# Layer-norm roots of the last eight chunks on ScalarE, GpSimd scaling five chunks, residual loads later in the order

## What was changed

For chunks 25 to 32 the variance goes to ScalarE, which takes the square root of variance + eps (sdl), and VectorE takes the reciprocal (root) just ahead of its use. The power on GpSimd and VectorE's add of eps remain for chunks 1 to 24. Chunk 30 moves from the path by ScalarE and GpSimd (fin, pg, pb) to the path by VectorE (sca, shf), so that GpSimd scales five chunks. Residual loads stand at the planned end of chunk p plus 14 us in SyncE's order, where it was 9 us.

```diff
+FIN = 25
+END = 30
...
# scalar_program
+                if s >= FIN:
+                    stages.append((e + us(1.9), 0, "sdl", s))
...
-                elif u == 3 and s < len(CHUNKS) - 2:
+                elif u == 3 and s < END:
                     stages.append((e + us(3.2), 1, "fin", s))
...
+                elif stage == "sdl":
+                    act.wait_ge(sem["agg"], k)
+                    run(sdt[:, k % 2, 0:1], mv[:, k % 2, 1:2], AF.Sqrt, "sdl", bias=eps[:, 0:1])
...
# vector_program
-                if s < 25 or s > 30:
+                if s < FIN or s >= END:
                     stages.append((e1 + us(2.3), 1, "sca", s))
                     stages.append((e1 + us(4.0), 1, "shf", s))
...
+            def root(k):
+                dve.wait_ge(sem["sdl"], k - FIN + 1)
+                v.reciprocal(out=mv[:, k % 2, 2:3], in_=sdt[:, k % 2, 0:1]).then_inc(sem["rcp"], 1)
...
                         v.bn_aggr(out=mv[:, k % 2, 0:2], in_=stt[:, k % 2].rearrange("p a s -> p (a s)")).then_inc(sem["agg"], 1)
+                        if k >= FIN:
+                            continue
...
                 elif stage == "shf":
                     Rt = home(k)
+                    if k >= FIN:
+                        root(k)
...
                 elif stage == "nmr":
+                    root(k)
                     dve.wait_ge(sem["rcp"], k)
...
# gpsimd_program
-                elif s < 31:
+                elif s < END:
                     stages.append((e1 + us(4.6), 1, "fin", s))
-                stages.append((e1 + us(1.9), 0, "pow", s))
+                if s < FIN:
+                    stages.append((e1 + us(1.9), 0, "pow", s))
...
# sync_program
-                    e = end("p2", (p, 0 if p == 0 else 1)) + us(9.0)
+                    e = end("p2", (p, 0 if p == 0 else 1)) + us(14.0)
...
-                stages.append((end("p2", (s, 1)) + us(9.5 if s < 31 else 5.5), 2, "out", s))
+                stages.append((end("p2", (s, 1)) + us(9.5 if s < END else 5.5), 2, "out", s))
```

More of the change, by code:

```diff
@@ L766, in scalar_program @@
                 elif stage == "fin":
-                    act.wait_ge(sem["nmr"], k - 24)
+                    act.wait_ge(sem["nmr"], k - FIN + 1)
                     run(home(k), home(k), AF.Identity, "fin", scale=mv[:, k % 2, 2:3], bias=mv[:, k % 2, 3:4])
@@ L1062, in vector_program @@
                         if k > 26:
-                            dve.wait_ge(sem["fin"], min(k - 26, 6))
+                            dve.wait_ge(sem["fin"], min(k - FIN - 1, END - FIN))
                         v.bn_aggr(out=mv[:, k % 2, 0:2], in_=stt[:, k % 2].rearrange("p a s -> p (a s)")).then_inc(sem["agg"], 1)
+                        if k >= FIN:
+                            continue
                         dve.wait_ge(sem["agg"], k)
@@ L1074, in vector_program @@
                     Rt = home(k)
+                    if k >= FIN:
+                        root(k)
                     e = 512 if k == len(CHUNKS) - 1 else 1024
-                    dve.wait_ge(sem["sca"], k if k < 25 else k - 6)
+                    dve.wait_ge(sem["sca"], k if k < FIN else k - END + FIN)
                     dve.wait_ge(sem["rcp"], k)
@@ L1080, in vector_program @@
                         stt_(Rt[:, e:], Rt[:, e:], mv[:, k % 2, 0:1], lnbc[:, 0, e:], ALU.subtract, ALU.mult, "sca")
-                        dve.wait_ge(sem["sca"], k - 5)
+                        dve.wait_ge(sem["sca"], k - END + FIN + 1)
                         stt_(Rt[:, e:], Rt[:, e:], mv[:, k % 2, 2:3], lnbc[:, 1, e:], ALU.mult, ALU.add, "shf")
                 elif stage == "nmr":
+                    root(k)
                     dve.wait_ge(sem["rcp"], k)
@@ L1210, in gpsimd_program @@
                     Rt = home(k)
-                    pool.wait_ge(sem["fin"], k - 24)
+                    pool.wait_ge(sem["fin"], k - FIN + 1)
                     tt_(Rt, Rt, lnbc[:, 0, :], ALU.mult, "pg")
-                    pool.wait_ge(sem["pg"], k - 24)
+                    pool.wait_ge(sem["pg"], k - FIN + 1)
                     tt_(Rt, Rt, lnbc[:, 1, :], ALU.add, "pb")
@@ L1304, in sync_program @@
                     Rt = home(k)
-                    if k < 31:
-                        sp.wait_ge(sem["pb"], k - 24)
+                    if k < END:
+                        sp.wait_ge(sem["pb"], k - FIN + 1)
                         d.dma_start(out=out_d[xi], in_=Rt).then_inc(sem["d_out"], 16)
-                    elif k == 31:
-                        sp.wait_ge(sem["shf"], 25)
+                    elif k < len(CHUNKS) - 1:
+                        sp.wait_ge(sem["shf"], k - END + FIN)
                         d.dma_start(out=out_d[xi], in_=Rt).then_inc(sem["d_out"], 16)
                     else:
-                        sp.wait_ge(sem["shf"], 26)
+                        sp.wait_ge(sem["shf"], k - END + FIN)
                         d.dma_start(out=out_d[xi][:, 0:512], in_=Rt[:, 0:512]).then_inc(sem["d_out"], 16)
-                        sp.wait_ge(sem["shf"], 27)
+                        sp.wait_ge(sem["shf"], k - END + FIN + 1)
                         d.dma_start(out=out_d[xi][:, 512:1024], in_=Rt[:, 512:1024]).then_inc(sem["d_out"], 16)
```

## The computation

```python
def hybrid_layer(x, w_in, ..., w_out, ln_g, ln_b):
    h = jnp.einsum("btd,de->bte", x, w_in)                        # (B, T, 4608)
    ...                                                           # three causal mixers A, B, C on slices of h
    y = jnp.concatenate([y_a, y_b, y_c], axis=-1)                 # (B, T, 1536)
    out = jnp.einsum("bte,ed->btd", y, w_out)                     # (B, T, 1024)
    return layer_norm(DEEPNORM_ALPHA * x + out, ln_g, ln_b)       # over 1024 channels

def layer_norm(x, g, b):
    mu = jnp.mean(xf, axis=-1, keepdims=True)
    xc = xf - mu
    var = jnp.mean(xc * xc, axis=-1, keepdims=True)
    y = xc * lax.rsqrt(var + LN_EPS) * g + b
```

## The kernel as it stood

| | us |
|---|---|
| time, median of 3 runs | 820.44 (817.53 to 948.51) |
| profiled execution, its time | 816.55 |
| its span, slowest core | 815.0 |
| TensorE busy | 769.4 (94%) |
| VectorE busy | 472.1 (58%) |
| ScalarE busy | 308.1 (38%) |
| GpSimd busy | 174.6 (21%) |
| chain that ended last: GpSimd's share | 5% |
| one table load of ScalarE | 1.283 (23 of them) |
| one sca or shf of VectorE, 128x1024 | 1.281 |

### Profiler output for the unedited kernel

One profiled execution on the slowest core, in us unless ns is written; L12 is line 12 of the kernel. 1 busy time (PEld: TensorE's weight loads), 2 busy tenths in 40 slices (PEclk: granted clock), 3 DMA queues, 4 the chain that ended last, 5 costly groups with the idle time before them and its releaser, 6 DMA issues.

```text
span 815.0 us, 15407 instructions; the slowest of 8 cores (810.5 to 815.0 us)
## 1 busy us (share of the span) xinstructions
PE 769.4 (94%) x5236; PEld 414.4 (51%) x5290; DVE 472.1 (58%) x801; ACT 308.1 (38%) x528; POOL 174.6 (21%) x256
## 2 busy tenths in 40 slices
PE   8899789999999999999999999999999999999990
PEld 7556456664444444445555567665444444444440
DVE  0222366874665568763664667885555457866445
ACT  1233276454221376343222267545111147435110
POOL 5101014111122121210221212221122121100574
PEclk9999899999999999999999999999999999999996
DMA  8978859995698775654897896995666665620132
GB/s 124 191 149 146 226 69 139 164 161 104 153 234 160 175 157 68 80 77 71 181 166 177 207 210 87 160 143 76 146 135 157 185 163 92 92 40 1 52 105 103
DMA packets 76604, 108.53 MB, mean 133 GB/s; under 512 B 24112, under 2 KB 45536, under 8 KB 76016
## 3 DMA queue, kind: packets, MB, share of 16 engines
q0 software_dynamic: 29072, 61.33, 46.7%
q1 hardware_dynamic: 47456, 46.20, 22.2%
HBM read 116.78 MB, written 16.78 MB: 164 GB/s over the span
## 4 chain that ended last, share of the span: by engine, by line
PE 68%; DMA 8%; DVE 6%; issue 5%; POOL 5%; ACT 5%; SPq 3%; DVEq 0%; POOLq 0%; ACTq 0%
PE ps L509 47%; PE ps L578 13%; PE ps L525 6%; DMA ucq<-ub 4%; DMA xT<-xint 3%; POOL Rb L1146 3%; SPq L1256 2%; ACT L614 1%; DMA par<-params 1%; ACT sgc L614 1%; PE ps L553 1%; ACT Rb L614 1%; DVE sgc L803 1%; DVE Rb L803 1%; DVE yb L806 1%
## 5 line engine op out<-in xcount | busy, mean ns | idle before, releaser
L509 PE MATMUL ps<-xT,wrg 128*128 128x512 bf16 (+6 forms) x2849 | 525.7, 338 | 9.6 <-DMA wrg<-w_in_r 1.9
L509 PEld LDWEIGHTS ps<-xT,wrg 128*128 128x128 bf16 x2880 | 278.9, 98 | 238.9 <-issue 17.8
L578 PE MATMUL ps<-wo,yb 128*128 128x512 bf16 x745 | 175.3, 379 | 1.2
L1134 POOL DMA_DIRECT2D wrg<-w_in_r x144 | 77.4, 540 | 436.2 <-PE ps L509 424.0
L578 PEld LDWEIGHTS ps<-wo,yb 128*128 128x128 bf16 x768 | 75.0, 98 | 86.0 <-issue 0.4
L803 DVE SCALAR_TENSOR_TENSOR Rb<-Rb,ps 128x512 f32<-128x512 f32 (+1 forms) x59 | 40.1, 680 | 77.5 <-PE ps L578 72.5
L803 DVE SCALAR_TENSOR_TENSOR sgc<-uac,par,sgc 128x384 f32<-128x384 f32 (+3 forms) x80 | 51.8, 647 | 34.6 <-ACT sgc L614 30.4
L525 PE MATMUL ps<-ucq,Lm 128*32 128x384 bf16 (+3 forms) x1280 | 62.6, 348 | 8.7 <-DVE sA L806 5.5
L614 ACT ACTIVATE sgc<-ps 128x384 f32<-128x384 f32 (+3 forms) x40 | 20.8, 520 | 130.8 <-PE ps L509 128.8
L1146 POOL TENSOR_TENSOR mv<-sdt,half 128x1 f32<-128x1 f32 x32 | 35.4, 1106 | 146.4 <-DVE sdt L1066 146.4
L803 DVE SCALAR_TENSOR_TENSOR Rb<-Rb,mv,lnbc_s 128x1024 f32<-128x1024 f32 x48 | 61.5, 1281 | 7.4 <-POOL mv L1146 6.2
(11 more groups left out here) (85 smaller groups left out, 515.4 us busy)
## 6 DMA issues: line engine op xcount, KB each, us to landing
wrg<-w_in_r POOLq DMA_DIRECT2D x144, 256.0 KB, 5.6
ucq<-ub SPq DMA_DIRECT2D x64, 135.0 KB, 4.6
Rb<-xin SPq DMA_DIRECT2D x16, 512.0 KB, 5.1
x1s<-Rb POOLq DMA_DIRECT2D x16, 512.0 KB, 5.1
Rb<-x1s SPq DMA_DIRECT2D x13, 512.0 KB, 4.0
ucq<-ub SPq DMA_DIRECT2D x64, 103.0 KB, 5.1
wo<-w_out_r POOLq DMA_DIRECT2D x24, 256.0 KB, 10.6
out<-Rb POOLq DMA_DIRECT2D x8, 512.0 KB, 5.5
```

The lines of the kernel that those rows point to most:

```text
L509: o = mm(p[:, 0:n], lhsT=wrg[:, k % NSLOT, kk, :], rhs=xT(kk, tok, n), start=(kk == 0), stop=(kk == 7))
L578: o = mm(po[0:n, :], lhsT=yb[:, ec, off:off + n], rhs=wo[:, ec, 512 * h:512 * h + 512], start=(idx == 0), stop=(idx == 11))
L1134: pool.h.dma_start(out=wrg[:, k % NSLOT].rearrange("p k c -> p (k c)"), in_=w_in_d[u // 2, ci]).then_inc(d_w[k % NSLOT], 16)
```

## Timing with the edit

Change in run time: -1.2%.

The changed kernel takes 806.17 us (median of 5 runs) against 820.44 us; the ratio is 0.9881, with a 95% interval of 0.9852 to 0.9909, so about 1.2% faster (0.0119 x 820.44 = 9.8 us). The ratio leaves out the executions, of either kernel, in which one half of the chip ran slower at a lower clock, so it is not the quotient of the two medians (0.983). The profiled execution has a span of 804.6 us, against 815.0.

What follows compares the result with a forecast made beforehand. It took GpSimd's 7.15 us rounds, against TensorE's 5.2 us a chunk, as the bound; an earlier last residual add and 0.5 us less waiting put the end near 804 against 815.0, 11 us less. Forecast 808 us, 804.5 to 813 in 8 of 10.

Steps and rivals of the forecast that it cites:

- rounds of 7.15 us: Last output projections: root to root on GpSimd, 788.39 to 795.53 us, against 5.2 us a chunk on TensorE.
- TensorE would set the pace afterwards: After the change GpSimd needs 4.8 us and VectorE about 3.5 us a chunk for five chunks, both under 5.2.
- it falls behind by about 1 us: Last three chunks: VectorE, at 5.9 us each, falls behind TensorE by about 1 us.
- The 5.9 us a chunk: VectorE's cost for each of the last three chunks: 3.5 us plus two passes of 1.28 us.
- the 4.1 us from VectorE's last instruction to the end: Close of the span: 4.1 us measured before the change, taken over unchanged for the new end.
- 10.7 for the last residual add: End of the kernel: the last residual add starts near 794.6 us in place of 805.32.
- the wait on the power: Between last residual add and VectorE's last instruction: 5.6 us, perhaps 0.5 less without waiting for the power.
- the 11 us: Whole gain expected in the span: end near 804 us against 815.0.
- The residual loads: Loads 5 us later in SyncE's order: little effect, gain at most TensorE's 3.0 us of waits for shifted copies.
- chunks waiting for a late load: Strongest way to a slower end: some 20 chunks wait 1 us each, TensorE stalls, about 829 us; no separate chance.
- The table rival: Milder rival on ScalarE: two table loads of 1.28 us a chunk cost about half the gain, 814 us; no separate chance.
- relief of GpSimd: End of the kernel: without the root, GpSimd has 4.8 us a chunk for five chunks, under TensorE's 5.2.

## Afterwards

### Why the prediction was right

The main cause: at the end of the kernel each chunk's root waited in GpSimd's queue behind 4.8 us of scaling of the chunk before, and VectorE, which takes its instructions in order, held the next residual adds behind that wait. It waited up to 3.47 us in a round. Taking the root out of that queue shortened the stretch from TensorE's last projections to the end from 62.9 to 53.0 us. With the roots alone moved to ScalarE it was 51.9 us and the kernel took 0.985 of its time before. With every root left on GpSimd, but ahead of the scaling in its order, it was 54.3 us and the kernel took 0.989. With five chunks in place of six as the only change it was 61.5 us.

- What bounds the end. The prediction took rounds of 7.15 us on GpSimd, against 5.2 us a chunk on TensorE, as the bound, and said that TensorE would set the pace afterwards. It does, until chunk 30: VectorE waits up to 0.90 us for TensorE before the residual add of a second half, where it had waited 3.46 us for the root. That wait was not the same in every round, as the prediction read it: it was 2.79 us at the first of the six roots behind a scaling, 3.3 to 3.5 at the next four and 1.43 at the last.

- The size of the backlog. The step that was mis-sized is "it falls behind by about 1 us", for the last three chunks that VectorE scales itself. The last residual add was expected 42.5 us after TensorE's last piece began (794.6 - 752.1); it came at 45.5. Of these 3.0 us, 2.1 are one pass: VectorE's first pass of chunk 30 took 3.38 us in place of 1.28, since GpSimd was adding b to chunk 29 at the same time. Without that add the pass took 1.28 us, and everything behind it moved 2.1 us forward. The Trainium skill states this in SBUF — State Buffer, section "Who interferes with whom": a VectorE instruction with two SBUF inputs contends with a GpSimd instruction that reads SBUF, and the one that starts second is blocked. The trace agrees: GpSimd's add started 0.05 us before VectorE's pass and kept its 2.35 us, and the pass ended 1.1 us after the add had. The other 0.9 us are VectorE's own: without that add the last two chunks still followed each other at 6.03 us, against 5.2 on TensorE, which puts VectorE 1.8 us behind TensorE's last matmul (43.41 - 41.60). The 5.9 us a chunk that the prediction counted would already have given 1.4 over the two chunks from chunk 30's last residual add to chunk 32's (2 x 0.7), where it put about 1.

- The close. The prediction let the 4.1 us from VectorE's last instruction to the end stand. They became 2.35. The drain is the instruction with which each engine closes the program. GpSimd's, 7.24 us from its last power at 807.6, had ended the span before, 1.8 us after the last store had landed; with no late work on GpSimd that drain was long over. One useless power put back at the end of the changed kernel made the stretch 1.5 us longer with VectorE's last instruction where it was.

- The sum. Of 11.2 us worked out (10.7 for the last residual add, 0.5 for the wait on the power), 7.7 and 0.5 came, and 1.75 from the drain that was not in it: 9.9. The errors have opposite signs, so the gain lies nearer to the 11 us than the steps deserve, which is luck. Nor is the forecast of 808 us that sum: 820.44 - 11 gives 809.4 and 816.55 - 11 gives 805.6, and it lies between them with no reason given, so that 806.17 us came close to it says little of the steps. The before and after runs also differ by the 0.7 us (medians 750.4 and 749.7) at which the cores reach the last piece.

- The residual loads. They were expected to do little. Put back to their old place they left the stretch at 53.0 us, and the kernel took 0.987 of its time before, as with the whole change (0.988). What would have made the kernel slower, chunks waiting for a late load, did not come: with the whole change VectorE stood idle for 79.4 us before 59 of the kernel's residual adds, and of these 79.2 ended with TensorE; no load is named for the rest. Nor was there a gain: TensorE's waits for the shifted copies went from 3.0 us to 3.6.

- The table rival. Had square root and scaling needed tables in turn, two loads a chunk would, by the prediction, have cost about half the gain. One load of 1.28 us stands before the first root and none behind it, 24 in the whole kernel where there were 23. The Trainium skill, ScalarE: Activation LUTs, section "Table sets: the hidden batching unit", says that cheap functions like identity are in every set; the trace agrees, as the scaling behind a root needed no load. A load is given there as about 2.7 us, of which the page's section "What ACT_TABLE_LOAD costs" counts about 1283 ns for the load itself and about 1380 ns for a drain. The trace agrees with the first, 1.28 us, and shows nothing of the second: the square root starts 0.01 us behind the load, and so does the next activation where ScalarE is busy on both sides (an activation that ends at 100.96 us, a load at 100.98, an activation at 102.27). The measurement decides.

- Five chunks in place of six. Counted as a relief of GpSimd, this part costs 1.1 us once the roots are gone: 53.0 us with five chunks against 51.9 with six, the residual loads at their old place in both. A chunk moved to VectorE costs it two passes of 1.28 us for one instruction of 0.21; and with six chunks on GpSimd, too, one pass of VectorE meets GpSimd's scaling (3.08 us in place of 1.28).

### What to carry to other kernels

When a short instruction that others wait for shares a queue with long ones, ask first for its place in that queue: one number in GpSimd's order shortened the end by 8.6 us, where moving the root to another engine gave 11.0. Find the end of the program in every engine's closing drain, not only in the last store: here GpSimd's work had to be over some 6.3 us before the last store landed, or its drain set the end. And check whether VectorE's two-input passes run beside GpSimd's elementwise work before counting either at its usual length.

### What the runs showed that was not expected

GpSimd's closing drain goes on for 6.3 to 6.7 us beyond the end of its last instruction, in all eight traces: to 793.6 after an add that ended at 787.26 in the changed kernel (6.3), to 814.84 after a power that ended at 808.5 before (6.3), to 790.7 after a pass that ended at 783.98 with the last add left out (6.7). VectorE's drain is 0.77 us and SyncE's 0.01.

VectorE and GpSimd kept each other out until the other's pass was over, in both directions as the traces read; only the first was tested by an experiment. VectorE lost 2.1 us in the changed kernel. In the kernel before, VectorE's first pass of chunk 31 came up at 799.78 us beside GpSimd's multiply and took 1.52 us, and GpSimd's next pass, which started while that one ran, took 3.14 in place of 2.35; the chain that ended last has both of GpSimd's (start, duration):

```profile
797.88 2.35 POOL xT L1146
...
800.37 3.14 POOL xT L1146
```

In both traces VectorE's pass ended 1.1 us after GpSimd's had: 788.34 after 787.26 with the whole change, 801.30 after 800.23 before.
